# Moving the last block's ones products of two FFNs from between their two parts into the next stage

## What was changed

`now(PENDING)` puts the two waiting steps into `ORDER` at once. It is now called only for an FFN that also has row sums behind its output part, the third. For the first and the second FFN the two steps stay in `PENDING` until `first_group` of the next stage takes them. The first FFN's last block is vector 7 of layer 0 and the second's is vector 4 of layer 1; neither is read in that first group.

```diff
             if rows:
                 for _ in rows[0]:
                     pass
-                now(PENDING)
+                if deep:
+                    now(PENDING)
             if rows and not deep:
                 rows_end()
             lin_deep(name + "o", w_out, G, ntok, mod, i0 + 2, after, name + "i", each=background(*deep) if deep else None)
```

## The computation

```python
for l in range(DEPTH):                       # 2 layers
    m_lat = (silu_c @ w_mod[l] + b_mod[l]).reshape(Bsz, N_MOD, 1, D)      # 9 vectors of 1024
    m_ctx = (silu_cc @ w_mod[l] + b_mod[l]).reshape(N_MOD, D)
    x = x + 0.5 * m_lat[:, 2] * swiglu(modulate(rms_norm(x), m_lat[:, 0], m_lat[:, 1]), ffn_in[l, 0], ffn_out[l, 0])
    ctx = ...                                # the same with m_ctx
    h_lat = modulate(rms_norm(x), m_lat[:, 3], m_lat[:, 4])
    ...                                      # mixer (even_mixer, then odd_mixer), gated by m_lat[:, 5]
    x = x + 0.5 * m_lat[:, 8] * swiglu(modulate(rms_norm(x), m_lat[:, 6], m_lat[:, 7]), ffn_in[l, 1], ffn_out[l, 1])
```

## Baseline

| | |
|---|---|
| median time | 3787.6 us |
| profiled execution, its own time | 3791.85 us |
| its span | 3790.0 us |
| TensorE (PE) busy | 3543.5 us, 93% |
| weight loads (PEld) busy | 2969.8 us, 78% |
| VectorE (DVE) busy | 2157.8 us, 57% |
| ScalarE (ACT) busy | 1416.4 us, 37% |
| chain that ended last | PE 76%, DVE 14%, DMA 5%, ACT 4% |
| mean granted TensorE clock | 0.968 of full speed |

### Its profile

The page is one execution under the profiler, slowest core; times in us unless marked ns, Lnnn a source line. Parts: engine busy times, 40 slices in busy tenths (PEclk is TensorE's granted clock), DMA queues, the critical chain, the costliest instruction groups (busy, mean ns, idle before and its releaser), DMA issues.

```text
span 3790.0 us, 61710 instructions
## 1 busy us (share of the span) xinstructions
PE 3543.5 (93%) x26870; PEld 2969.8 (78%) x26870; DVE 2157.8 (57%) x3440; ACT 1416.4 (37%) x2310; POOL 145.1 (4%) x258
## 2 busy tenths in 40 slices
PE   6999999888799999999987999999999999999898
PEld 4887885778778878877875998767887778879898
DVE  3765445777756763567466554653464443566675
ACT  3222334444332222322245543443242332445553
POOL 0110000000000100010100000020000000010000
PEclk8999998899999999999998999999999999999999
DMA  6664120000025652465624552221224552223453
GB/s 221 210 196 138 52 91 28 3 3 3 3 78 178 200 161 95 162 217 187 137 96 154 158 186 82 67 73 61 89 89 167 179 176 100 82 91 129 153 182 112
DMA packets 268413, 453.90 MB, mean 120 GB/s; under 512 B 15376, under 2 KB 158864, under 8 KB 262896
## 3 DMA queue, kind: packets, MB, share of 16 engines
q1 hardware_dynamic: 241296, 357.79, 28.8%
q0 software_dynamic: 26848, 92.17, 8.2%
HBM read 447.24 MB, written 1.94 MB: 119 GB/s over the span
## 4 chain that ended last, share of the span: by engine, by line
PE 76%; DVE 14%; DMA 5%; ACT 4%; issue 2%; SPq 0%; DVEq 0%; ACTq 0%
PE bank L1129 75%; DVE W L1957 4%; DVE W L1948 3%; DVE WR L1948 2%; ACT W L1603 2%; ACT WR L1603 1%; DMA ring<-in_w_ada 1%; PE bank L1374 1%; DMA ring<-in_w_up 1%; DMA ring<-in_w_mod 1%; DVE H L1948 1%; DVE HL L1948 1%; DMA ring<-in_ffn_out 1%; DVE small L2265 0%; ACT H L1603 0%
## 5 line engine op out<-in xcount | busy, mean ns | idle before, releaser
L1129 PE MATMUL bank<-HH,WR 128*128 128x512 f32 (+1 forms) x9312 | 2440.2, 349 | 79.1 <-DVE WR L1948 49.2
L1129 PEld LDWEIGHTS bank<-HH,WR 128*128 128x128 f32 x9312 | 1648.2, 193 | 333.8 <-DVE WR L1948 62.7
L1129 PE MATMUL bank<-HL,WR 128*128 128x512 f32 (+1 forms) x4656 | 1606.1, 345 | 0.0
L1948 DVE TENSOR_TENSOR WR<-ring,WR 128x2048 fp32r<-128x2048 f32 (+3 forms) x300 | 673.4, 2249 | 533.6 <-ACT WR L1603 533.0
L1129 PEld LDWEIGHTS bank<-HL,WR 128*128 128x128 f32 x4656 | 898.6, 193 | 96.9
L1603 ACT ACTIVATE WR<-ring 128x2048 fp32r<-128x2048 f32 (+3 forms) x300 | 561.8, 1879 | 820.3 <-PE bank L1129 621.6
L1603 ACT ACTIVATE W<-bank 64x256 f32<-64x256 f32 (+3 forms) x676 | 294.0, 444 | 789.1 <-PE bank L1129 745.0
L1129 PE MATMUL bank<-W 64*64 64x64 f32 (+5 forms) x6304 | 351.6, 249 | 50.0 <-ACT W L1603 29.1
L1957 DVE SCALAR_TENSOR_TENSOR W<-ring,vec,W 128x1024 f32<-128x1024 f32 x252 | 311.6, 1280 | 89.6 <-DMA ring<-in_w_mod 66.0
L1129 PEld LDWEIGHTS bank<-W 64*64 64x64 f32 (+3 forms) x6304 | 266.1, 141 | 121.6 <-ACT W L1603 48.9
L1957 DVE SCALAR_TENSOR_TENSOR W<-bank,vec,W 128x510 f32<-128x510 f32 (+1 forms) x206 | 130.5, 634 | 186.5 <-ACT W L1603 182.9
(11 more groups left out here) (114 smaller groups left out, 2215.0 us busy)
## 6 DMA issues: line engine op xcount, KB each, us to landing
ring<-in_ffn_in SPq DMA_DIRECT2D x176, 512.0 KB, 5.1
ring<-in_w_mod POOLq DMA_DIRECT2D x128, 512.0 KB, 4.5
ring<-in_w_in SPq DMA_DIRECT2D x52, 1024.0 KB, 5.1
ring<-in_ffn_out SPq DMA_DIRECT2D x176, 256.0 KB, 3.6
ring<-in_w_up SPq DMA_DIRECT2D x88, 512.0 KB, 5.0
ring<-in_w_ada SPq DMA_DIRECT2D x32, 1024.0 KB, 5.7
ring<-in_w_down SPq DMA_DIRECT2D x88, 256.0 KB, 3.5
ring<-in_w_ada POOLq DMA_DIRECT2D x32, 512.0 KB, 4.6
```

Source lines behind the costliest of these rows:

```text
L1129: return e.matmul(o, l, r, start=start, stop=stop, skip_group_check=True)
L1948: put(e.tensor_tensor(o, a, b, op), *events)
```

## Measured

New time over old: 0.9969, so close to no change.

The changed kernel takes 3776.7 us, the median of 7 runs (3770.0 to 3782.0), against 3787.6 us for the kernel before on the same chip (7 runs, 3784.6 to 3792.1). The ratio is 0.9969, with a 95% interval of 0.9958 to 0.9981: a gain of 7 to 16 us. Single runs of one kernel differ by 8 to 12 us here, so what the change did is read from stretches of the traces and not from the medians alone.

The account below looks back on a forecast made before the run. TensorE, walking its steps in order, was taken to bound the kernel; 15.1 us gained at two places less 3.4 us for the moved steps gave 11.7 us net, so 3776 us, range 3771 to 3783.

Parts of the forecast that it names:

- 7.6 us at each place: Between input and output part of the first two FFNs: TensorE starts the output part 7.6 us earlier, 15.1 us together.
- HL and not the accumulation would release TensorE: At the output part's start: HL's tiles are ready at 314.29 us, ahead of VectorE's last accumulation.
- the start needs both HL tiles: At the output part's first slab: it needs HL's first two tiles, ready at 314.29 us against a start at 321.86.
- The price in the new place: In the next stage's first group: the two steps cost 0.75 and 0.95 us, 1.7 us per place, 3.4 in all.
- The clock was near neutral: At the output part's start: the clock still falls and returns after a similar time; staying up in one place gains 2 to 3 us.
- The way to the slower side: In the next stage's first group: delayed second-half norm loses 7 us per place, net -2.3, 3790 us; chance of slower 0.04.

## Looking back

### Why the prediction was right

**The main cause of the gain is that TensorE reaches the output part of the first two FFNs earlier: 3.88 and 4.65 us after the input part's last matmul instead of 11.71 and 12.36 us.** (To the start of its first matmul, which overlaps the end of the steps ahead of it, it was 11.57 and 12.22 us.) The steps that stood between are the ones products: the first sums VectorE's row products over the partitions, the second brings the sums back to them. What is gone is 7.83 and 7.71 us; the prediction had 7.6 us at each place. It took the time at which the output part can start from the end of its first two HL tiles, the fp32r remainders of the right-hand side, which VectorE makes ahead of the last accumulation. That HL and not the accumulation would release TensorE was right: the last accumulation ends 3.5 us after TensorE has gone on.

**That the start needs both HL tiles was wrong, and the 7.6 us held since two errors nearly cancel.** After the change TensorE starts at 313.12 us, 0.14 us behind the first tile and 0.46 us ahead of the second's end, so it could go 0.5 us sooner than the prediction took. But HL itself came 0.2 and 0.3 us later after the input part than in the kernel before (3.06 and 3.82 us against 2.86 and 3.51). That these two nearly offset each other is luck.

**What the change took away, a wait and the two steps.** TensorE's list ran in order: it waited for VectorE's last accumulation, multiplied, waited for ScalarE's copy and multiplied again. The Trainium skill says of TensorE, in the page TensorE: Matmul & The Clock Gate, section The mechanism, that matmuls are "strict FIFO, no reordering"; the traces agree, since in the kernel before no output matmul started ahead of the products although the first two HL tiles were ready 7.6 us sooner. From the end of the input part to the same matmul in the next stage, both places together, the trace took 298.8 us before and 285.2 after the change, 13.6 us less. With TensorE's wait for the accumulation put back and both steps left in the next stage it took 291.0 us. By that run the wait is worth 5.8 us and the two steps with the copy between them 7.8; but 1.5 us of the 7.8 are an accumulation that came sooner in that execution. By the changed kernel's own trace the wait is 6.9 us, since the accumulation ends 3.45 us after TensorE's start at each place. So each is worth 6 to 8 us and neither is the whole. The medians do not show the split: the kernel with the wait put back took 3776.0 us, as the changed one did.

**The price in the new place was mis-sized a little.** The prediction took 1.7 us per place from the lengths of the rows behind the third FFN: half of a row of 16 matmuls, 0.75 us, and 0.95 us. The stretch that holds the steps grew by 1.34 and 1.35 us (18.62 to 19.96 and 18.20 to 19.55). At the first place the first step added 0.85 us, more than half the row, since the norm's own eight matmuls take 0.64 us without it. The second added 0.49 us: its row of 0.95 us overlaps the matmuls behind it, and in the kernel before two matmuls just behind that spot took 0.80 us instead of their usual 0.40, a delay that is gone after the change. With the second step alone moved, that delay is still there, and the stretch grew by 0.78 and 0.81 us.

**The clock was near neutral, as forecast.** The prediction set 4 to 5 us of idle time after against about 12 before; the 12 is the whole distance, in which TensorE idled 7.2 to 7.8 us and then 0.72. The clock fell in the pause after the change too. The output part took 119.14 us instead of 118.73 in the first FFN, 0.4 us more, and 118.03 instead of 119.15 in the second, 1.1 us less. Together: 15.54 - 2.69 + 0.71 = 13.56 us by the traces, 11.7 us predicted, and a ratio of 0.9969 measured, which is 11.7 us of 3787.6 with an interval of 7 to 16. That the last two agree to a tenth is luck, with an interval so wide.

**The way to the slower side did not occur.** It had the inserted steps delay the second half's norm and with it every tile behind it. TensorE idles 0.86 us in that stretch of the first place after the change (19.96 - 19.10) and 1.00 us before (18.62 - 17.62), and 0.72 against 0.86 us in the second: the steps added no wait, and the rest of the stretch only moved back by their 1.35 us.

**What the prediction did not see** is that late sums and not the place made the steps dear. With both steps left between the parts and the accumulations spread at 0.64 instead of 0.6 per column tile, so that the last one ends 9.4 us before the input part does, the stretch between the parts took 2.86 us, the clock stayed full there, and the kernel took 3765.3 us against 3785.1 for the kernel before, about 18 us less where the change gives about 12. Against the changed kernel the two places together are 9.7 us shorter: 2.8 in the pauses, 4.2 in output parts that run at full clock from their start, 2.7 in the next stage, which has nothing to take in. 5.0 us are lost again in the first FFN's input part. About 1.6 us of the 2.86 would pass in any case until the first HL tile is there, so the steps cost some 1.3 us between the parts, an estimate from the rows of that trace, against 1.34 in the next stage. Whether moving the steps would still gain anything once the sums are early is open: no run did both.

### What to carry to other kernels

When a helper product stalls an in-order engine, ask what its operand waits for and whether that can be ready earlier, before moving the product: a product whose operand is ready can sit in a pause that exists anyway, at full clock, and by the estimate above it cost no more there than elsewhere. When it is moved, the gain is not the wait that the profile shows but the part of it up to the next thing that releases the following work (here the first HL tile, 3.5 us ahead of the accumulation's end), plus the products and the gaps between them, less what they cost at full clock in the new place. Ask which single tile releases the first matmul, and not which tiles the whole slab needs. Where runs scatter by more than the change is worth, compare the same stretches of both traces, from one named instruction to another; unchanged code showed 9 us of scatter here.

### What the runs showed of the hardware

How long the granted clock stayed at the lower of its two levels after a pause went with what TensorE did in between. In the kernel before, TensorE multiplied the first ones products at 317.34 and 1384.80 us, paused 0.72 us, multiplied the second step's and went on with the output part at 321.72 and 1389.18 us; the granted clock was back only in the windows behind that row (stretch, length, PE busy, clock, DMA share, GB/s):

```profile
1384.80 1.94 PE L1129 MATMUL bank<-W,cst 128*32 128x512 f32 x8 [7.84 <-DVE W L1957]
...
326.00:327.00 1.00, 1.00 (x4) 0.72 1.07 410
1394.00:1395.00 1.00, 1.00 (x4) 0.53 1.05 404
1395.00:1396.00 1.00, 1.00 (x6) 1.00 0.67 258
```

The mean of 0.72 between the levels 0.50 and 1.00 puts the change at 326.56 us, and 0.53 puts the other at 1394.94: 9.2 and 10.1 us after the first product. After the change TensorE starts at 313.12 and 1373.63 us with wide matmuls and no further gap:

```profile
318.00:319.00 1.00, 1.00 (x5) 0.72 0.90 344
1376.00:1377.00 1.00, 1.00 (x5) 0.66 0.00 0
```

Here it is back at 318.56 and 1376.68 us, after 5.4 and 3.0 us. With the wait put back, where the output part starts as densely, full clock came after 6.0 and 3.9 us, by the same kind of windows. So after like starts it differed by up to 3 us. Counted from the output part's first matmul, the 4.8 and 5.8 us of the kernel before lie in that spread: the ones products, the gap and the second step ahead of it had brought full clock no nearer. With only the second step moved the ones products ran at 314.73 and 1377.40 us and the output part followed without a gap; full clock came 5.1 and 4.0 us after the ones products, which is 3.3 and 2.1 us into the output part. These output parts were the shortest at each place of those that began at half clock, 118.05 and 117.54 us, against 116.47 us where the clock did not fall. In these traces the second step and the gap before it thus cost more than their own time. Of the clock the Trainium skill says, in the page TensorE: Matmul & The Clock Gate, section What's actually happening, that "the default state is throttled, and activity releases the throttle"; the traces agree, since full clock came back after all eight pauses at half clock once TensorE was busy again. Whether the gap or the narrow products of the second step held it back was not separated, and with two places per kernel the part of chance is not known.

Of the pauses between and in the parts that were read here, those without products, of 3.3 to 7.8 us, all ended at half clock. The two of 2.85 and 2.86 us that were filled with products except for 0.73 us kept the full clock.
